# Sums of activations from whole turned chunks, and latent pairs moved between the gate pairs

**Profiler page.** How to read it: one execution, slowest core, us unless ns; L and a number is a source line. 1 busy time by engine, 2 the same in 40 slices (tenths; PEclk the granted TensorE clock), 3 DMA queues, 4 the chain that set the end, 5 groups by cost and what they waited for, 6 DMA issues and landing times.

```text
span 2135.5 us, 33183 instructions
## 1 busy us (share of the span) xinstructions
PE 2053.4 (96%) x13240; PEld 1692.1 (79%) x13240; DVE 1366.1 (64%) x1634; ACT 936.1 (44%) x1175; POOL 922.5 (43%) x645
## 2 busy tenths in 40 slices
PE   8599999999899999999999999799999999999997
PEld 8588888887678888888888887677777777777775
DVE  6764444445957567777755428967766776776774
ACT  5212111111355466666651023355655655555663
POOL 4776555555455457666652420232222232222221
PEclk9799999999899999999999999899999999999999
DMA  4122244543457733222224442578888877888873
GB/s 148 45 101 98 101 149 154 168 154 101 155 195 241 252 129 109 65 67 66 76 86 148 164 156 90 206 284 306 315 315 312 303 270 272 315 314 315 307 289 104
DMA packets 168649, 397.66 MB, mean 186 GB/s; under 512 B 16480, under 2 KB 88160, under 8 KB 168544
## 3 DMA queue, kind: packets, MB, share of 16 engines
q1 hardware_dynamic: 153952, 343.78, 43.8%
q0 software_dynamic: 7680, 20.98, 4.3%
q10 hardware_dynamic: 6912, 31.46, 4.1%
HBM read 317.53 MB, written 78.64 MB: 186 GB/s over the span
## 4 chain that ended last, share of the span: by engine, by line
PE 82%; DVE 12%; ACT 2%; issue 1%; POOL 1%; DMA 1%; SPq 0%; DVEq 0%; POOLq 0%; ACTq 0%
PE PS L1580 24%; PE PS L406 12%; PE PS L407 12%; PE PS L408 12%; PE PS L1611 8%; PE PS L1374 3%; DVE topi L2571 1%; DVE s_raw L2177 1%; DVE small L2444 1%; PE PS L1361 1%; PE PS L1365 1%; PE PS L1362 1%; PE PS L1363 1%; PE PS L1364 1%; DVE topv L2569 1%
## 5 line engine op out<-in xcount | busy, mean ns | idle before, releaser
L406 PE MATMUL PS<-act_hi,w_hi 128*128 128x256 f32 (+1 forms) x800 | 278.0, 348 | 31.6 <-ACT stg L1757 18.2
L407 PE MATMUL PS<-act_lo,w_hi 128*128 128x256 f32 (+1 forms) x800 | 273.5, 342 | 0.0
L408 PE MATMUL PS<-act_hi,w_lo 128*128 128x256 f32 (+1 forms) x800 | 272.7, 341 | 0.0
L969 POOL TENSOR_SCALAR prob<-prob,small 128x1024 f32<-128x1024 f32 (+1 forms) x80 | 200.6, 2507 | 120.7 <-DVE small L2459 120.7
L1039 POOL DMA_INDIRECT y_s<-ob_s,ixs_s x16 | 44.0, 2749 | 352.7 <-DVE ob_s L2731 352.7
L406 PEld LDWEIGHTS PS<-act_hi,w_hi 128*128 128x128 f32 x800 | 154.5, 193 | 48.3 <-POOL w_lo L874 20.2
L408 PEld LDWEIGHTS PS<-act_hi,w_lo 128*128 128x128 f32 x800 | 154.1, 193 | 17.0
L407 PEld LDWEIGHTS PS<-act_lo,w_hi 128*128 128x128 f32 x800 | 154.7, 193 | 14.6
L1580 PE MATMUL PS<-ehi,xT_hi 128*128 128x512 f32 x520 | 165.5, 399 | 0.6 <-DVE xT_lo L2645 0.4
L1580 PE MATMUL PS<-elo,xT_hi 128*128 128x512 f32 x520 | 160.5, 390 | 0.0
L1580 PE MATMUL PS<-ehi,xT_lo 128*128 128x512 f32 x520 | 160.5, 390 | 0.0
(11 more groups left out here) (374 smaller groups left out, 5566.7 us busy)
## 6 DMA issues: line engine op xcount, KB each, us to landing
raw<-in_w_gate SPq DMA_DIRECT2D x64, 1024.0 KB, 8.9
raw_more<-in_w_up SPq DMA_DIRECT2D x32, 1024.0 KB, 11.9
raw_w<-in_w_up SPq DMA_DIRECT2D x32, 1024.0 KB, 16.6
w_raw<-in_w_in SPq DMA_DIRECT2D x16, 1024.0 KB, 7.7
w_raw<-in_w_down SPq DMA_DIRECT2D x15, 1024.0 KB
stg<-in_w_down SPq DMA_DIRECT2D x15, 1024.0 KB, 7.7
gt<-in_w_down SPq DMA_DIRECT2D x15, 1024.0 KB, 12.9
raw_end<-in_w_down SPq DMA_DIRECT2D x15, 1024.0 KB, 14.7
```

Source lines behind the costliest of these rows:

```text
L406: pe.matmul(out, lh, rh, start=first, stop=False)
L407: pe.matmul(out, lh, rl, start=False, stop=False)
L408: return pe.matmul(out, ll, rh, start=False, stop=last)
L969: pool.tensor_scalar(prob[:, n % 3, 0:kn], prob[:, n % 3, 0:kn], prec[:, s:s + 1], None, ALU.mult).then_inc(S["norm_pool"], 1)
```

**Timings so far.**

| quantity | before |
| --- | --- |
| median of 3 runs | 2135.25 us (2133.81 to 2138.78) |
| profiled execution, its own time | 2137.33 us |
| span of the profile | 2135.5 us |
| busy: TensorE, VectorE, ScalarE, GpSimd | 96%, 64%, 44%, 43% of the span |
| 53.6 to 71.8 us: TensorE busy, granted clock | 0.00 us, 0.64 |
| 71.8 to 87.4 us: TensorE busy, granted clock | 11.91 us, 0.83 |
| 560 to 577 us: TensorE busy, granted clock | 8.44 us, 0.82 |
| 577 to 610 us: TensorE busy, granted clock | 28.22 us, 0.78 |

**Reference program.**

```python
def _layer(x, norm1_g, w_in, ...):
    h = _rmsnorm(x, norm1_g)
    p = h @ w_in                       # (1280 x 1024) @ (1024 x 4544)
    uv = p[..., OFF_UV:OFF_CQ]         # 2 x 1024 columns
    c_q = p[..., OFF_CQ:OFF_CKV]       # 256
    c_kv = p[..., OFF_CKV:OFF_KR]      # 128
    k_rope = p[..., OFF_KR:OFF_GA]     # 64
    g_a = jax.nn.sigmoid(p[..., OFF_GA:OFF_GB])   # 1024
    g_b = jax.nn.sigmoid(p[..., OFF_GB:IN_COLS])  # 1024
    a_out = _chunk_gmlp(uv, v_norm_g, w_spatial, b_spatial, w_a_out)
    b_out = _mla(c_q, c_kv, k_rope, q_norm_g, w_uq, kv_norm_g, w_ukv, q_head_g, k_head_g, w_b_out)
    x = x + (g_a * a_out + g_b * b_out) @ w_out
    x = x + _expert_choice_ffn(_rmsnorm(x, norm2_g), w_router, w_gate, w_up, w_down)
    return x

# in _chunk_gmlp: v = rmsnorm(gelu(v)); sv = w_spatial[g] @ v + b; a = (gelu(u) * sv) @ w_a_out
# in _mla:        q = rmsnorm(c_q) @ w_uq; kv = rmsnorm(c_kv) @ w_ukv; rotary on k_rope
```

**Modification.**

- ScalarE writes each of the eight turned prompt chunks twice: rounded to `act_hi`, and whole to a new tile `h_raw`. VectorE takes `act_lo` of these chunks from `h_raw`, and TensorE's next chunk waits for the copy and not for `act_lo`.
- The four sums are one VectorE operation each, of quarters of `h_raw`, partly in place. GpSimd's three operations are gone. The low parts of the sums, four more operations, come after the sums of all, in pair 1.
- The latent pairs are numbers 14 and 15, ahead of the last two gate pairs; the gating groups go with pairs 6 to 13. The results of the latent pairs go by `ct` and `kvt` and not by `stg`; their norms and the rotary key are made beside pairs 15, 16 and 17.
- The query's rotary table is scaled in pair 2, turned in pair 3, stored, and loaded again behind pair 17.
- In the projection A 20 units, not 8, stand beside the first two tiles, and 60 of the rest, not 72, beside the others.

```diff
 
 PAIRS = 18
-P_V, P_U, P_GATE, P_CQ, P_KV = 0, 4, 8, 16, 17
+P_V, P_U, P_GATE, P_CQ, P_KV = 0, 4, 8, 14, 15
+P_MIX, P_LAST = 6, PAIRS - 1
 HK = KD // 2
...
 
 def eased_no(p, n):
 
-    return 6 * (p - 1) + n
+    return 6 * (p - 1) + n - 4 * max(0, min(p, P_KV + 1) - P_CQ)
+
+
+def stored_no(p):
+
+    return p - max(0, min(p, P_KV + 1) - P_CQ)
+
+
+def high_no(c):
+
+    return 2 * c + 1 if c < NCH_P else 2 * NCH_P + 1 + c - NCH_P
+
+
+def raw_no(c):
+
+    return 2 * c + 2
 
 
...
 def split_units(k, n):
 
-    if k < KD - 2:
+    if k < 2:
         return range(0)
-    if k == KD - 2:
-        return range(n // 2, n // 2 + 1) if n % 2 else range(0)
-    return range(3 + n, 4 + n) if n < 5 else range(0)
+    if k < KD - 1:
+        return range(3 * (k - 2) + n // 2, 3 * (k - 2) + n // 2 + 1) if n % 2 else range(0)
+    return range(15 + n, 16 + n) if n < 5 else range(0)
 
 
 def tile_units(i, s):
 
     q = 24 * (i - 2) + s
-    return range(8 + q * 72 // 82, 8 + (q + 1) * 72 // 82) if q < 82 else range(0)
+    return range(20 + q * 60 // 82, 20 + (q + 1) * 60 // 82) if q < 82 else range(0)
...
         def pair_out(p, j):
 
             dst, first = (v_d, P_V) if p < P_U else (u_d, P_U) if p < P_GATE else (g_d, P_GATE)
-            return dst[2 * (p - first) + j]
+            return dst[2 * (stored_no(p) - first) + j]
+
+        def sums_of(p):
+
+            return ct if p == P_CQ else kvt if p == P_KV else stg
 
         def banks(p):
...
             split(1, 1, 1)
-            pool.wait_ge(S["n1_lo"], NCH_P)
-            for n, (a, b, op) in enumerate(((A11(f32(act_hi[:, :, :])), A21(f32(act_hi[:, :, :])), ALU.subtract),
-                                            (s3_raw, A11(f32(act_lo[:, :, :])), ALU.add),
-                                            (s3_raw, A21(f32(act_lo[:, :, :])), ALU.subtract))):
-                if n > 0:
-                    pool.wait_ge(S["pool_step"], n)
-                pool.tensor_tensor(s3_raw, a, b, op).then_inc(S["pool_step"], 1)
-
             def split_block(n, raw_):
...
@@ -1087,7 +1103,10 @@
             def n1_turn(n):
                 pe.wait_ge(S["n1_xn"], n + 1)
                 if n > 1:
-                    pe.wait_ge(S["n1_lo"], n - 1 if n < NCH - 1 else n)
+                    if n < NCH - 1:
+                        pe.wait_ge(S["n1_hi"], raw_no(n - 2))
+                    else:
+                        pe.wait_ge(S["n1_lo"], n)
                 for k in range(KD):
                     last = pe.transpose(n1_bank(n)[:, k * P:(k + 1) * P], x_in[:, n, k * P:(k + 1) * P], ident[:])
...
-                if P_GATE <= p < P_CQ:
+                if P_MIX <= p < P_CQ:
                     if i in (0, 1, 3):
-                        group_in(p - P_GATE, (0, 1, None, 2)[i])
+                        group_in(p - P_MIX, (0, 1, None, 2)[i])
                     if i in (4, 5, 6):
-                        group_mix(p - P_GATE, i - 4)
-                if p == P_U + 1 and i == 1:
+                        group_mix(p - P_MIX, i - 4)
+                if p == P_U - 1 and i in (3, 4, 5):
+                    turn_table(i - 3)
+                if p == P_U + 1 and i == 0:
                     pe.wait_ge(S["v_acc"], 4 * P_U - 1)
+                    pe.wait_ge(S["latent_act"], 3)
                     channel_sums(rs_v, 0)
                 if p == P_KV and i == 1:
-                    pe.wait_ge(S["latent_dve"], 6)
-                    channel_sums(rs_q, 3)
-                if p == P_KV and i in (3, 4, 5):
-                    turn_table(i - 3)
+                    pe.wait_ge(S["latent_dve"], 5)
+                    pe.wait_ge(S["sp_act"], at("sp_act", 3 * KD))
...
                         pe.wait_ge(S["evac"], 6)
-                        pe.wait_ge(S["s_dve"], 11)
+                    if i in (3, 4, 7):
+                        pe.wait_ge(S["s_dve"], {3: 6, 4: 7, 7: 8}[i])
                 elif i == 0:
...
@@ -1729,8 +1754,10 @@
             def n1_high(n):
                 act.wait_ge(S["n1_tr"], n + 1)
                 b = 4 if n % 2 and n < NCH - 1 else 6
-                act.activation(act_hi[:, :, n * P:(n + 1) * P], bank(b, D).rearrange("p (k t) -> p k t", k=KD),
-                               ACT.Copy).then_inc(S["n1_hi"], 1)
+                src = bank(b, D).rearrange("p (k t) -> p k t", k=KD)
+                act.activation(act_hi[:, :, n * P:(n + 1) * P], src, ACT.Copy).then_inc(S["n1_hi"], 1)
+                if n < NCH_P:
+                    act.activation(h_raw[:, :, n * P:(n + 1) * P], src, ACT.Copy).then_inc(S["n1_hi"], 1)
 
             n1_root(0)
...
             def s_high(n):
 
-                act.wait_ge(S["s_dve"], (3, 6, 9)[n])
+                act.wait_ge(S["s_dve"], (2, 3, 1, 4)[n])
                 act.wait_ge(S["n1_tr"], NCH)
-                dst = A21(act_hi[:, :, :]) if n == 2 else s_hi[:, n]
-                act.activation(dst, s_raw[:], ACT.Copy).then_inc(S["s_act"], 1)
+                if n == 3:
+                    act.wait_ge(S["tile_pe"], 5)
+                dst = A21(act_hi[:, :, :]) if n == 3 else s_hi[:, n]
+                src = (A21(h_raw[:, :, :]), A11(h_raw[:, :, :]), s3_raw[:], A12(h_raw[:, :, :]))[n]
+                act.activation(dst, src, ACT.Copy).then_inc(S["n1_hi"], 1)
 
             for n, (g, b) in enumerate([(0, 0), (1, 0), (0, 1), (0, 2), (1, 1), (1, 2)]):
                 t0, tn = BLOCKS[b]
                 act.wait_ge(S["tile_pe"], n + 1)
                 act.activation(stg[:, g, t0:t0 + tn], lin_set(g, b), ACT.Gelu).then_inc(S["evac"], 1)
+                for q in {0: (0,), 2: (1,), 3: (2,), 4: (3,)}.get(n, ()):
+                    s_high(q)
                 if n in (3, 5):
+                    j = n // 5
                     act.wait_ge(S["evac"], n + 1)
-                    act.dma_start(pair_out(P_V, g if n == 5 else 0), stg[:, g if n == 5 else 0, :])\
-                        .then_inc(stored[g if n == 5 else 0], 16)
-                if n in (0, 2):
-                    s_high(n // 2)
-                if n == 4:
...
 
             for p in range(1, PAIRS):
-                grp = p - P_GATE if P_GATE <= p < P_CQ else None
+                grp = p - P_MIX if P_MIX <= p < P_CQ else None
+                latent = p in (P_CQ, P_KV)
+                ease(p, 0)
                 if p == P_U + 1:
                     roots(rs_v, D, 0)
-                ease(p, 0)
                 if grp is not None:
                     group_token(grp, 0)
+                if P_MIX < p <= P_CQ:
+                    store_y(p - 1 - P_MIX)
+                if not latent:
+                    ease(p, 1)
                 if p == P_KV:
-                    roots(rs_q, QR, 3)
-                if p > P_GATE and p - 1 < P_CQ:
-                    store_y(p - 1 - P_GATE)
-                if p < P_KV:
-                    ease(p, 1)
+                    roots(rms, QR, 3)
+                if p == P_KV + 1:
+                    roots(rms, KVR, 6)
                 if grp is not None:
                     group_token(grp, 1)
                     group_token(grp, 2)
                 ease(p, 2)
-                if p < P_KV:
-                    for n in range(3, 6):
-                        ease(p, n)
-                if p < P_CQ:
+                if p == P_U - 1:
+                    for r in range(3):
+                        table_turned(r)
+                if p == P_LAST:
+                    rotary_turned(0)
+                    rotary_turned(1)
+                    y_part(0)
+                    y_part(1)
+                if not latent:
+                    ease(p, 3)
+                    if p == P_LAST:
+                        y_part(2)
+                        act.wait_ge(S["latent_dve"], 12)
+                        act.wait_ge(S["block_pe"], block_no(PAIRS, 0))
+                        act.activation(ckv_hi[:], kvt[:, 0, :], ACT.Copy).then_inc(S["latent_act"], 1)
+                        query_high(0)
+                        query_high(1)
+                    ease(p, 4)
+                    ease(p, 5)
                     act.wait_ge(S["eased"], eased_no(p, 6))
                     for j in range(2):
                         act.dma_start(pair_out(p, j), stg[:, j, :]).then_inc(stored[j], 16)
-
-            for r in range(3):
-                table_turned(r)
-            for k in range(HK):
+            for k in range(3, KD):
                 y_part(k)
-            for m in range(2):
-                query_high(m)
...
 
             def n1_low(n):
-                dve.wait_ge(S["n1_hi"], n + 1)
-                b = 4 if n % 2 and n < NCH - 1 else 6
-                dve.tensor_tensor(act_lo[:, :, n * P:(n + 1) * P], bank(b, D).rearrange("p (k t) -> p k t", k=KD),
-                                  f32(act_hi[:, :, n * P:(n + 1) * P]), ALU.subtract).then_inc(S["n1_lo"], 1)
+                if n < NCH_P:
+                    dve.wait_ge(S["n1_hi"], raw_no(n))
+                    src = h_raw[:, :, n * P:(n + 1) * P]
+                else:
```

(168 more changed lines are left out.)

153 lines of the change are left out of this document (69 added, 84 removed).

**Forecast.** TensorE, busy 96% of the span, sets the time, so time is won only where it stands still or is clocked lower. 14 us at the start and 10 us at the end of the pairs sum to 24 us: 2111 us, range 2099 to 2124.

**Effect.** The kernel now needs 1.3% less time.

| quantity | before | after |
| --- | --- | --- |
| median | 2134.59 us (4 runs, 2133.81 to 2138.78) | 2108.5 us (4 runs, 2105.43 to 2108.59) |
| ratio after/before | | 0.987, 95% interval 0.9853 to 0.9887 |
| profiled execution, its own time | 2137.33 us | 2108.47 us |
| span of the profile | 2135.5 us | 2106.8 us |
| TensorE busy | 2053.4 us | 2046.3 us |

The change makes the kernel 26.1 us faster. TensorE does the same 13240 matmuls; its busy time falls by 7.1 us, at a higher mean granted clock, and the other 21.6 of the 28.7 us between the spans are time in which it no longer stands still.

The account below looks back on a forecast made before the run.

Parts of the forecast that it names:

- only passing on VectorE's delay: Before the first block: ScalarE's gelu copy queues behind rounding of sums that come from a row of VectorE operations; wait 18.2 us.
- The gain at the start: Start of the pairs, where TensorE waits 18.2 us and 3.7 us: net 14 us less.
- 15 us for the shorter row: Start of the pairs: 4 VectorE sums for 7 plus GpSimd's 3, no second low-part pass; 15 us less.
- 2 to 4 us for the added ScalarE copies: Normalisation, partly paced by ScalarE: eight extra copies of about 1 us each give 2 to 4 us back.
- 2 us for the clock: Start of the pairs: less idling means a higher granted clock (0.64 in that gap), some 2 us won.
- The gain at the end of the pairs: End of the pairs, where TensorE waits 7.4, 4.8 and 2.7 us: net 10 us less.
- 7 us for the wait for the rotary key: End of the pairs: with latent pairs earlier, VectorE's 8.14 us reciprocal lies under matmuls; the 7.4 us wait goes, counted 7 us.
- 2 us for gaps that early units fill: End of the pairs: projection units placed earlier fill gaps of TensorE, 2 us won.
- 2 us for new short waits: Pairs 15 to 17: new short waits of TensorE take 2 us off the gain.
- 3 us of clock: End of the pairs: 3 us won by the clock.
- The wait for GpSimd's weight split at the third tile: Projection A: this 4.8 us wait stays or grows, since more projection units stand beside those tiles.
- The way in which the forecast saw the kernel become slower: Copies delay normalisation 8 us, latent work stalls TensorE 6 us in each of three pairs: near 2141 us; slower, chance 0.03.

**Why the prediction was right, and where its terms were off.**

**Main cause.** The first pair of weight tiles waited for a row of VectorE operations, those that make the activation sums. The change cut that row, from seven sums in 24.4 us to four in 9.2 us, and nothing behind lost what was won. With this part of the change alone (whole copies of the turned chunks, one operation for each sum, none on GpSimd) the kernel took 2114.74 us, 20.3 us less than before, of the 26.1 us that the whole change gives. Four redundant operations put into VectorE's row of the changed kernel cost 8.0 us again, with no sums on GpSimd; in part they did so by slowing GpSimd's weight splits beside them.

**The forecast took ScalarE, which the profile names for the longest wait, to be only passing on VectorE's delay: right.** Before, TensorE waited 18.2 us at the first block, by the profile for a gelu copy of ScalarE, and 3.7 us at the fourth block for VectorE. With ScalarE's rounding moved behind that copy and nothing else changed, the waits became 8.1 and 13.0 us and the time stayed (2134.31 us, ratio 1.0001). The name in the longer wait was that of a queue in between; the shorter wait named the engine whose work came last.

**The gain at the start, 14 us forecast: right in direction, too small.** 20 us were measured: the lead at pair 2 is 19.9 us in the trace, and the sums alone gave 20.3 us. The terms were 15 us for the shorter row, less 2 to 4 us for the added ScalarE copies, so about 12 us less standing still, and 2 us for the clock. Up to pair 2 TensorE stood still for 12.8 us and not 29.7 us, 16.9 us less, and was busy 3.0 us less for the same matmuls. The copies did cost what was forecast: the last chunk was rounded at 46.08 us, not 42.12 us, 4.0 us later. What was mis-sized is the row. The sums themselves became 15.2 us shorter, which is the 15 us of the forecast (three operations fewer at 2.58 us are 7.7 us of it; how the rest was reached it does not say). It left out what stood between them: two low parts (5.5 us) and two waits for their rounding (4.1 us), which now come beside the first blocks. And two of the four sums are now made between chunks, before the last is turned. The last sum is ready at 52.96 us and not at 78.43 us, 25.5 us earlier, more than the 21.9 us that TensorE had waited. Between 53.6 and 87.4 us TensorE was busy 31.82 us and not 11.91 us, at a granted clock of 1.00 and not 0.73. How much of it is owed to GpSimd no longer working beside VectorE was not measured by itself. An estimate from the traces: the first three sums of before took 14.0 us beside GpSimd's work, and at the 2.29 us of a sum beside none they would have taken 6.9 us, so some 7 us.

**The gain at the end of the pairs, 10 us forecast: right in kind, too large, and one term had the wrong sign.** Moving the latent pairs and the units alone gave 7.3 us. The forecast was 7 us less standing still (7 us for the wait for the rotary key, 2 us for gaps that early units fill, less 2 us for new short waits) and 3 us of clock. From pair 2 to the first scores TensorE stood still 4.2 us less and was busy 2.7 us less for the same matmuls, so the clock was sized right and the standing still was not. The 7.4 us wait for the rotary key went, as forecast. The step that failed is that early units fill gaps. These units project the latents to heads. With 12 of them put back to their old place TensorE stood still for 14.27 us in that stretch, with them early for 16.75 us (before: 21.0 us): they cost 2.5 us and did not give 2. The kernel with the units back took 2101.88 us against 2108.5 and 2108.45 us in two sets of runs of the changed kernel; the rest of that difference goes with the granted clock, and its cause stays open. The wait for GpSimd's weight split at the third tile, which was to stay at 4.8 us or grow, was replaced by one of 7.1 us for VectorE, whose gating of a finished tile stood behind the work of the early units. Inside the pairs the lead shrinks from 19.9 to 10.7 us up to pair 17, as pairs 15 and 16 take 30.05 and 30.63 us where a plain pair takes 24.86 us; part of that is work that stood elsewhere before.

**The way in which the forecast saw the kernel become slower, near 2141 us: it did not come true; both of its costs were there, but small.** The added copies held the normalisation up by 4.0 us, not 8, and in each of the three pairs with latent work TensorE waited 1.4 to 2.6 us in all, not 6. The two parts of the change together are worth 26.1 us, nearly the 27.6 us of the parts alone, so they hinder each other little, if at all.

**The sum.** 24 us forecast, 26.1 us measured: 6 us too little at the start, some 3 us too much at the end of the pairs. That the time came out near the forecast is in part luck, two errors of opposite sign.

**What to carry to other kernels.**

Where a wait names one engine and a later, shorter wait of the same stage names another, test the later one first: reordering the named queue moved about 10 us of waiting from one block to another and won nothing. Count the operations in the row that the last wait hangs on; keeping one whole copy of the operand, so that each sum is one operation and not two or three over high and low parts, was worth 20 us here, together with taking the sums off GpSimd, for eight copies on ScalarE, which was busy 44% of the span. Count what stands between those operations too: here it was 9.5 us that the forecast left out. Work placed early to fill gaps must leave room in the queue that frees the next buffer: 20 units in place of 8 ahead of a tile made TensorE stand still 2.5 us longer.

**What the runs showed of the hardware that was not expected.**

An operation of VectorE that is short by itself can take as long as the GpSimd operation beside it: a 128 x 64 product took 0.21 us and, beside GpSimd's 2.39 us low part, 2.36 us. The other way round, GpSimd's low part of a 128 x 512 block took 3.21 us beside a VectorE operation and 1.29 us with VectorE idle, in the changed kernel:

```profile
53.52 3.21 POOL L890 TENSOR_TENSOR w_lo<-w_raw,w_hi 128x512 fp32r<-128x512 f32 x1
...
84.07 1.29 POOL L890 TENSOR_TENSOR w_lo<-w_raw,w_hi 128x512 fp32r<-128x512 f32 x1
```

VectorE's two-input operation ran from 53.00 to 55.58 us; around the second row it was idle, from 81.23 to 85.30 us. The Trainium skill, page "SBUF — State Buffer", section "Who interferes with whom", says that a VectorE instruction with two inputs in SBUF contends with a GpSimd instruction that reads SBUF, through a port that the two share. These rows agree with it.

With four redundant operations added to VectorE's row the same effect shows as a price on both sides: the four took 11.78 us beside GpSimd's splits, where the four sums, all but the last ahead of the splits, took 9.2 us; and GpSimd ended its first four blocks 6.9 us later.
